# Value units and quarters of x loaded first, tile 0's values ahead of its forget columns

## The diff under test

The loads begin with a quarter of x and the first value unit, then take turns: a quarter of x, the next value unit; the forget units follow. ScalarE and VectorE split in the same order. TensorE makes both value blocks of tile 0 together, k step by k step as the units come, and then the four forget columns; the sums of tile 0 are spread behind column 0, the factors behind column 1, the sums of tile 1 behind column 3. On ScalarE both value copies of tile 0 come ahead of the root of tile 1. On VectorE two scales of tile 0 move behind the first sum of squares of tile 1 and into its low parts. In tile 1 the first flip of tile 0's keys moves from behind column 1 to behind column 2, the second from behind column 2 to behind column 3; the spread of tile 2's sums follows it, then value block 0, and only then the update of the state by tile 0, then value block 1.

```diff
--- before.py
+++ after.py
@@ -79,6 +79,7 @@
 
 
 CHUNKS = (slice(0, KD // 2), slice(KD // 2, KD))
+PAIRS = [slice(k, k + 2) for k in range(0, KD, 2)]
 
 
 FIRST_BANKS = (0, 1, 4, 5)
@@ -106,6 +107,14 @@
 def col_f(n, h):
 
     return COL_F_OWN + h if n == OWN else COL_F + n * NH + h
+
+
+def turn(u):
+
+    return (u - RES_I) % RESIDENT
+
+
+FIRST_UNITS = [(RES_I + n) % RESIDENT for n in range(RESIDENT)]
 
 
 def parity(ap):
@@ -275,7 +284,7 @@
     par_in, ident_here, consts_in, out_sent = sem("par_in"), sem("ident_here"), sem("consts_in"), sem("out_sent")
     x_here = [sem("x_here0"), sem("x_here1")]
     unit0_first = sem("unit0_first")
-    x_first = [sem(f"x_first{i}") for i in range(len(CHUNKS))]
+    x_first = [sem(f"x_first{i}") for i in range(len(PAIRS))]
     first_hi_made, first_lo_made = sem("first_hi_made"), sem("first_lo_made")
     hx_hi_made, hx_lo_made = sem("hx_hi_made"), sem("hx_lo_made")
     first_sig, tok_inv_made = sem("first_sig"), sem("tok_inv_made")
@@ -330,10 +339,9 @@
 
     def place_of(u):
 
-        if u < RAW:
-            return raw[u], raw_in[u], 16
         if u < RESIDENT:
-            return staged[u - RAW], staged_in[u - RAW], 16
+            n = turn(u)
+            return (raw[n], raw_in[n], 16) if n < RAW else (staged[n - RAW], staged_in[n - RAW], 16)
         m = u - RESIDENT
         return raw[m % RAW], raw_in[m % RAW], 16 * (m // RAW + 2)
 
@@ -376,7 +384,7 @@
     def _(sp):
         def load_first(i):
 
-            sp.dma_start(x_early[:, CHUNKS[i], :], x_t[0, :, CHUNKS[i], :]).then_inc(x_first[i], 16)
+            sp.dma_start(x_early[:, PAIRS[i], :], x_t[0, :, PAIRS[i], :]).then_inc(x_first[i], 16)
 
         def load_x(n):
 
@@ -394,15 +402,17 @@
 
         sp.dma_start(params[:, :], par).then_inc(par_in, 16)
         load_first(0)
-        sp.dma_start(raw[0][:, CHUNKS[0], :], w_units[0][:, CHUNKS[0], :]).then_inc(unit0_first, 16)
-        sp.dma_start(raw[0][:, CHUNKS[1], :], w_units[0][:, CHUNKS[1], :]).then_inc(raw_in[0], 16)
-        load_first(1)
-        for u in range(1, 5):
+        sp.dma_start(raw[0][:, CHUNKS[0], :], w_units[RES_I][:, CHUNKS[0], :]).then_inc(unit0_first, 16)
+        sp.dma_start(raw[0][:, CHUNKS[1], :], w_units[RES_I][:, CHUNKS[1], :]).then_inc(raw_in[0], 16)
+        for i in range(1, len(PAIRS)):
+            load_first(i)
+            load_unit(FIRST_UNITS[i])
+        for u in FIRST_UNITS[4:6]:
             load_unit(u)
         consts = ((ident[:, :], ident_in), (gm_w[:, :, :], gm_wt), (lnb_row[:, :], ln_b.broadcast_to([P, NH * P])),
                   (bs_row[:, :], gm_bs.broadcast_to([P, NH * P])), (masks[:, :], masks_in))
         sp.dma_start(*consts[0]).then_inc(ident_here, 16)
-        for u in range(5, RESIDENT):
+        for u in FIRST_UNITS[6:]:
             load_unit(u)
         load_x(1)
         for dst, src in consts[1:]:
@@ -453,7 +463,7 @@
 
         def first_hi(n, k):
 
-            act.wait_ge(x_here[n] if n else x_first[k // (KD // 2)], 16)
+            act.wait_ge(x_here[n] if n else x_first[k // 2], 16)
             act.activation(h_hi[:, k, half(n)], x_of(n)[:, k, :], ACT.Copy, scale=par_col(C_MIXN + k)).then_inc(hx_hi_made, 1)
 
         def square(n):
@@ -536,33 +546,33 @@
         act.activation(lower[:, 1, :], lower[:, 0, :], ACT.Exp).then_inc(exp_made, 1)
 
         act.wait_ge(par_in, 16)
-        for k in range(4):
+        for k in range(2):
             first_hi(0, k)
         act.wait_ge(unit0_first, 16)
-        act.activation(res_hi[0][:, CHUNKS[0], :], raw[0][:, CHUNKS[0], :], ACT.Copy).then_inc(first_hi_made, 1)
+        act.activation(res_hi[RES_I][:, CHUNKS[0], :], raw[0][:, CHUNKS[0], :], ACT.Copy).then_inc(first_hi_made, 1)
         act.wait_ge(raw_in[0], 16)
-        act.activation(res_hi[0][:, CHUNKS[1], :], raw[0][:, CHUNKS[1], :], ACT.Copy).then_inc(hi_made, 1)
-        for k in range(4, KD):
-            first_hi(0, k)
-        split_hi(1)
-        split_hi(2)
+        act.activation(res_hi[RES_I][:, CHUNKS[1], :], raw[0][:, CHUNKS[1], :], ACT.Copy).then_inc(hi_made, 1)
+        for n in range(1, NH):
+            first_hi(0, 2 * n)
+            first_hi(0, 2 * n + 1)
+            split_hi(FIRST_UNITS[n])
         square(0)
-        for u in range(3, 7):
+        for u in FIRST_UNITS[4:7]:
             split_hi(u)
         root(0)
-        split_hi(7)
+        split_hi(FIRST_UNITS[7])
         first_inverse(0)
         square(1)
         for k in range(KD):
             first_hi(1, k)
+        values(0, 0)
+        values(0, 1)
         root(1)
-        values(0, 0)
         sigmoids(0, 0)
         sigmoids(0, 1)
         first_inverse(1)
         sigmoids(0, 2)
         sigmoids(0, 3)
-        values(0, 1)
         square(2)
         keys_copy(0, 0)
 
@@ -759,7 +769,7 @@
 
         def split_lo(u):
 
-            dve.wait_ge(hi_made, u + 1)
+            dve.wait_ge(hi_made, (turn(u) if u < RESIDENT else u) + 1)
             m = u - RESIDENT
             if m == 0:
                 dve.wait_ge(lo_made, RESIDENT)
@@ -890,27 +900,31 @@
         dve.wait_ge(zeroed, 3)
         def first_unit(ks, made, lo):
             dve.wait_ge(made, 1)
-            dve.tensor_tensor(res_lo[0][:, ks, :], raw[0][:, ks, :], res_hi[0][:, ks, :].bitcast(F32), ALU.subtract).then_inc(lo, 1)
-
-        for k in range(4):
+            dve.tensor_tensor(res_lo[RES_I][:, ks, :], raw[0][:, ks, :], res_hi[RES_I][:, ks, :].bitcast(F32),
+                              ALU.subtract).then_inc(lo, 1)
+
+        for k in range(2):
             first_lo(0, k)
         first_unit(CHUNKS[0], first_hi_made, first_lo_made)
         first_unit(CHUNKS[1], hi_made, lo_made)
-        for k in range(4, KD):
-            first_lo(0, k)
-        split_lo(1)
-        split_lo(2)
+        for n in range(1, NH):
+            first_lo(0, 2 * n)
+            first_lo(0, 2 * n + 1)
+            split_lo(FIRST_UNITS[n])
+        split_lo(FIRST_UNITS[4])
         sum_squares(0)
-        split_lo(3)
-        split_lo(4)
+        for u in FIRST_UNITS[5:7]:
+            split_lo(u)
         dve.wait_ge(ident_here, 16)
         first_factors(0)
-        for u in range(5, RESIDENT):
-            split_lo(u)
-        for h in range(NH):
-            first_scale(0, h)
+        split_lo(FIRST_UNITS[7])
+        first_scale(0, 0)
+        first_scale(0, 1)
         sum_squares(1)
+        first_scale(0, 2)
         for k in range(KD):
+            if k == KD // 2:
+                first_scale(0, 3)
             first_lo(1, k)
         first_factors(1)
         for h in range(2):
@@ -1329,46 +1343,28 @@
             b = c % 2 if n else FIRST_BANKS[h]
             if n:
                 bank_free(c)
-            if n or h:
-                pe.wait_ge(hi_made, RES_F + h + 1)
-            if n == 0 and h == 0:
-
-                hi, lo = res_hi[RES_F], res_lo[RES_F]
-                for k in range(KD):
-                    if k == 0:
-                        pe.wait_ge(first_hi_made, 1)
-                    if k == KD // 2:
-                        pe.wait_ge(hi_made, 1)
-                    pe.wait_ge(hx_hi_made, k + 1)
-                    pe.matmul(bank[0][:, 0:T], hi[:, k, :], h_hi[:, k, half(0)], start=k == 0, stop=False)
-                    pe.wait_ge(hx_lo_made, k + 1)
-                    pe.matmul(bank[0][:, 0:T], hi[:, k, :], h_lo[:, k, half(0)], start=False, stop=False)
-                    if k == 1:
-                        pe.wait_ge(first_lo_made, 1)
-                    if k == KD // 2:
-                        pe.wait_ge(lo_made, RES_F + 1)
-                    for j in range(k + 1) if k == 1 else (k,) if k else ():
-                        mm = pe.matmul(bank[0][:, 0:T], lo[:, j, :], h_hi[:, j, half(0)], start=False, stop=j == KD - 1)
-                mm.then_inc(col_done, 1)
-                return
+            pe.wait_ge(hi_made, turn(RES_F + h) + 1)
             three(bank[b][:, 0:T], res_hi[RES_F + h], res_lo[RES_F + h], lambda k: h_hi[:, k, half(n)],
-                  lambda k: h_lo[:, k, half(n)], range(KD), wait_lo=RES_F + h + 1,
+                  lambda k: h_lo[:, k, half(n)], range(KD), wait_lo=turn(RES_F + h) + 1,
                   ready=input_ready(n) if h == 0 else None, between=between).then_inc(col_done, 1)
 
         def first_values():
 
-            dst = bank[2][:, :]
             for k in range(KD):
                 u, cols = RES_I + k // 2, slice(k % 2 * NH, (k % 2 + 1) * NH)
-                pe.wait_ge(hi_made, u + 1)
-                pe.matmul(dst, h_hi[:, k, 0:P], res_hi[u][:, cols, :], start=k == 0, stop=False)
-                pe.matmul(dst, h_lo[:, k, 0:P], res_hi[u][:, cols, :], start=False, stop=False)
-            first_factors(0)
-            for k in range(KD):
-                u, cols = RES_I + k // 2, slice(k % 2 * NH, (k % 2 + 1) * NH)
-                pe.wait_ge(lo_made, u + 1)
-                mm = pe.matmul(dst, h_hi[:, k, 0:P], res_lo[u][:, cols, :], start=False, stop=k == KD - 1)
```

(40 more changed lines are left out.)

## What the kernel has to compute

```python
def reference(x, ...):                       # one layer, D = 1024, 2048 tokens
    h = _rmsnorm(x, mix_norm[l])
    z = h @ w_in[l]
    u, v, q, f, i, og, gates = _split_cols(z, IN_SIZES)
    a = _gmlp_branch(gelu(u), gelu(v), ...)  # 128-token blocks
    b = _hgrn2_branch(q, f, i, og, ...)      # linear recurrence over all earlier tokens
    y = sigmoid(gate_a) * (a @ w_br_gm[l]) + sigmoid(gate_b) * (b @ w_br_hg[l])
    x = x + y @ w_out[l]
    h = _rmsnorm(x, ffn_norm[l])
    x = x + _conv_ffn(h, w_up[l], conv_w[l], conv_b[l], w_down[l])
    return _rmsnorm(x, final_norm)

def _hgrn2_branch(q, f, i, og, lb, norm_g):
    forget = lb + (1.0 - lb) * sigmoid(f)
    k = (1.0 - lb) * sigmoid(-f)
    # chunkwise: state = decay * state + (k * later decays)^T v, with v = i
    ...
```

## Baseline

| | before |
|---|---|
| time, median of 3 runs | 569.66 us (569.57 to 569.7) |
| span of the profiled execution, slowest core | 569.0 us (cores 566.9 to 569.0) |
| PE busy | 559.4 us, 98% |
| DVE busy | 434.0 us, 76% |
| ACT busy | 311.5 us, 55% |
| chain that ended last | PE 89%, DMA 3%, DVE 2%, SPq 2%, ACT 1% |
| busy in 25 to 30 us, of 5.00 | PE 4.86, DVE 4.25, ACT 3.18 |
| busy in 30 to 35 us, of 5.00 | PE 5.00, DVE 4.93, ACT 4.38 |
| busy in 45 to 50 us, of 5.00 | PE 5.00, DVE 4.83, ACT 1.74 |
| granted TensorE clock, 0 to 200 us | 1.00 in every stretch |

### Its profile

How to read it: one execution, slowest core, us unless ns; L and a number is a source line. 1 busy time by engine, 2 the same in 40 slices (tenths; PEclk the granted TensorE clock), 3 DMA queues, 4 the chain that set the end, 5 groups by cost and what they waited for, 6 DMA issues and landing times.

```text
span 569.0 us, 10570 instructions; the slowest of 8 cores (566.9 to 569.0 us)
## 1 busy us (share of the span) xinstructions
PE 559.4 (98%) x4300; PEld 538.6 (95%) x4300; DVE 434.0 (76%) x777; ACT 311.5 (55%) x484; POOL 1.7 (0%) x8
## 2 busy tenths in 40 slices
PE   8999999999999999999999999999999999999995
PEld 8889989898998989989999999999999999999995
DVE  4699996886969385945848788889998888885652
ACT  4785646364553314445347564657776666657541
POOL 1000000000000000000000000000000000000000
PEclk9999999999999999999999999999999999999998
DMA  8962123030300003455323575654786655657741
GB/s 199 299 206 106 37 75 112 1 112 1 112 1 2 1 0 112 137 160 157 119 98 112 184 202 169 176 160 149 202 232 193 190 185 185 184 149 223 225 147 74
DMA packets 27056, 76.61 MB, mean 135 GB/s; under 512 B 2304, under 2 KB 9728, under 8 KB 27008
## 3 DMA queue, kind: packets, MB, share of 16 engines
q1 hardware_dynamic: 27008, 75.94, 44.4%
HBM read 74.88 MB, written 1.05 MB: 133 GB/s over the span
## 4 chain that ended last, share of the span: by engine, by line
PE 89%; DMA 3%; DVE 2%; SPq 2%; ACT 1%; issue 1%; DVEq 0%; ACTq 0%
PE bank L1278 22%; PE bank L1271 22%; PE bank L1272 21%; PE bank L1391 5%; PE bank L1392 5%; PE bank L1393 5%; DMA staged<-w_units 2%; PE bank L1427 2%; DMA raw<-w_units 1%; PE bank L1406 1%; PE bank L1485 1%; PE bank L1487 1%; PE bank L1486 1%; SPq L393 1%; PE bank L1501 1%
## 5 line engine op out<-in xcount | busy, mean ns | idle before, releaser
L767 DVE TENSOR_TENSOR w_lo<-raw,w_hi 128x1024 fp32r<-128x1024 f32 x116 | 141.4, 1222 | 63.3 <-ACT w_hi L447 62.7
L447 ACT ACTIVATE w_hi<-raw 128x1024 fp32r<-128x1024 f32 x116 | 122.5, 1057 | 71.8 <-PE bank L1278 38.6
L1271 PE MATMUL bank<-h_hi,w_hi 128*128 128x258 f32 x528 | 129.6, 283 | 0.0
L1272 PE MATMUL bank<-h_lo,w_hi 128*128 128x258 f32 x528 | 129.3, 282 | 0.0
L1272 PEld LDWEIGHTS bank<-h_lo,w_hi 128*128 128x128 f32 x528 | 99.6, 189 | 0.1
L1271 PEld LDWEIGHTS bank<-h_hi,w_hi 128*128 128x128 f32 x528 | 99.6, 189 | 0.1
L1278 PE MATMUL bank<-h_hi,w_lo 128*128 128x258 f32 x528 | 74.3, 283 | 0.0
L1278 PEld LDWEIGHTS bank<-h_hi,w_lo 128*128 128x128 f32 x528 | 68.0, 189 | 0.0
L1271 PE MATMUL bank<-h_hi,res_hi 128*128 128x256 f32 x248 | 59.1, 281 | 0.4 <-ACT res_hi L447 0.4
L1272 PE MATMUL bank<-h_lo,res_hi 128*128 128x256 f32 x248 | 58.0, 276 | 0.0
L1271 PEld LDWEIGHTS bank<-h_hi,res_hi 128*128 128x128 f32 x248 | 46.6, 188 | 0.7 <-ACT res_hi L447 0.6
(11 more groups left out here) (285 smaller groups left out, 1037.2 us busy)
## 6 DMA issues: line engine op xcount, KB each, us to landing
raw<-w_units SPq DMA_DIRECT2D x118, 512.0 KB, 4.3
x_in<-x_t SPq DMA_DIRECT2D x7, 1024.0 KB, 8.5
staged<-w_units SPq DMA_DIRECT2D x5, 512.0 KB, 12.8
x_early<-x_t SPq DMA_DIRECT2D x2, 512.0 KB, 7.5
out<-fin SPq DMA_DIRECT2D x4, 256.0 KB, 2.4
raw<-w_units SPq DMA_DIRECT2D x2, 256.0 KB, 6.5
masks<-masks_in SPq DMA_DIRECT2D x1, 512.0 KB, 13.0
gm_w<-gm_wt SPq DMA_DIRECT2D x1, 256.0 KB, 15.0
```

Of the source, the lines that this page charges most:

```text
L447: act.activation(dst[:, :, :], src[:, :, :], ACT.Copy).then_inc(hi_made, 1)
L767: dve.tensor_tensor(lo[:, :, :], place_of(u)[0][:, :, :], hi[:, :, :].bitcast(F32), ALU.subtract).then_inc(lo_made, 1)
L1271: pe.matmul(dst, hi[:, k, :], rhs_hi(k), start=first and n == 0, stop=False)
L1272: pe.matmul(dst, hi[:, k, :], rhs_lo(k), start=False, stop=False)
```

## Measured

Run time went up by 1.2%.

| | before | after |
|---|---|---|
| time, median | 569.68 us (569.57 to 569.87) | 576.48 us (576.21 to 578.12) |
| ratio to before | | 1.0117, 95% interval 1.0098 to 1.0136 |
| span of the profiled execution, slowest core | 569.0 us | 574.9 us |
| PE / DVE / ACT busy | 559.4 / 434.0 / 311.5 us | 562.6 / 434.5 / 311.5 us |
| mean granted clock of the cores | 0.995 to 0.997 | 0.990 to 0.996 |

The account below looks back on a forecast made before the run. VectorE was taken to bound about 25 to 65 us, TensorE the rest. Tile 2 starting 0.6 us later, 0.2 of it already lost to low parts, gave 0.4 us slower: 570.1 us, range 568.0 to 571.6.

Parts of the forecast that it names:

- TensorE saves 3 to 4 us of idle time in tile 0: Tile 0, under the loads: running both value blocks there was estimated to leave TensorE 3 to 4 us less idle before tile 1.
- VectorE comes 0 to 1 us earlier to tile 2's sum: VectorE's chain from tile 1's squares (31.05 us) to the sum's low part (50.45 us): 0 to 1 us earlier, 0.4 in the middle.
- the update of the state now lies behind the wait for tile 2's sum: Tile 1: TensorE waits until 50.5 us, then 12.0 us of values and flips plus 1.80 update; tile 2 starts 0.6 later.
- tile 2 starts no earlier than VectorE lets it: Start of tile 2 (63.72 us): low parts are written 62.18 to 64.53, so TensorE's savings count only as VectorE moves forward.

## Looking back

### Why the prediction was wrong

The main cause of the 6.8 us: TensorE spreads tile 0's norm factors late, at 31.44 us instead of 26.95 as a mean of the eight cores. ScalarE's copy of them, its squares of tile 1, VectorE's sums, low parts and factors of tile 1 and so TensorE's tile 1 all stand behind that in their queues. Of the 6.20 us by which tile 2 starts later, 4.49 are there at that moment. They add up from 1.6 us for both value blocks ahead of the forget columns (2.7 us more matmuls ahead of the sums, 1.1 us less between sums and factors), 1.9 us more waiting for the second unit, and 1.4 us that are mostly half rate behind that wait, less 0.4 us by which the first matmul came earlier. With x loaded in halves again and the rest of the change kept, the factors were 1.9 us late (28.85 us), so 2.6 of the 4.49 us hang on the pieces in which x is loaded.

With dummy matmuls in the wait for the second unit, tile 1 in its old order and ScalarE's squares of tile 1 ahead of its copy of the factors, all three at once, the way from these factors to tile 2 was as long as before (35.82 and 35.77 us, in part by chance, as the eight cores range from 35.2 to 37.3), and the kernel was still 0.69% slower (interval 0.42 to 0.97), with the factors 3.4 us late.

- That TensorE saves 3 to 4 us of idle time in tile 0: wrong, and the first step to fail. The prediction named no row for this idle time. TensorE's real work begins at 10.52 us as a mean, when the first unit is split, and four columns then ran until the sums at 22.59 us with 0.31 us of waiting for loads. All waits of 0.1 us or more from there to tile 2 add up to 0.6 us as a mean and 1.7 us on the slowest core, so 3 to 4 us were never there to save. The new order added one instead: 2.23 us of waiting for the second unit.

- That VectorE comes 0 to 1 us earlier to tile 2's sum: this is the step that failed worst. It came 5.5 us later (55.92 for 50.45 us on the slowest core). The prediction named the right chain (seventh unit, root, eighth split, factors, squares, sums), yet placed the factors by the arrival of the units and gave the work that TensorE now has ahead of them no price. They are placed by TensorE's own order: the sums stand behind 24 pairs of value matmuls and one forget column, 13.6 us of work (24 at 0.455 us, and 2.72), where it was four columns, 10.9 us. From the first matmul to the sums it took 18.09 us instead of 12.07: 2.7 us more work, 1.9 us more waiting for the second unit, and most of the remaining 1.4 us is half rate (with dummy matmuls in that wait, the clock at 1.00 and the gap 0.3 us longer, it took 16.82 us). Between the sums and the factors 1.1 us came back.

- The clock was not in the prediction at all. Behind the wait for the second unit it fell to 0.50 (1.2 GHz) on seven of eight cores, and pairs of value matmuls came 0.85 us apart instead of 0.455; behind the wait for tile 1's factors (2.15 us on every core) it fell again on two. With ten dummy matmuls in each of the two waits the clock was 1.00 on all cores, and the ratio went from 1.0117 to 1.0078. The one core of the changed kernel without a fall up to the columns of tile 0 still took 571.0 us, 3.6 more than the same core before. The Trainium skill describes this loss in "TensorE: Matmul & The Clock Gate", section "HAM oscillation — how this bites in real kernels": a clock that falls while TensorE waits for a load, so that the work behind it starts at half rate. This trace agrees in kind, with 0.50 behind 1.92 us of waiting on the slowest core, though there the work between two waits was shorter than the wait and here it is longer (3.0 us).

- That the new loads change only the order was taken for granted without a word, and it was wrong. With x in quarters the loads moved 2.05 MB in the first 12 us instead of 2.48; with x in halves again and the rest of the change kept it was 2.51 MB, the wait for the second unit was 0.90 us, and the ratio 1.0087. The two intervals overlap (1.0062 to 1.0113 against 1.0098 to 1.0136), so the time alone does not settle it; the bytes moved and the wait do, over eight cores. The Trainium skill, "DMA: Bandwidth & Descriptors", section "Bandwidth", gives small transfers a lower share of the peak, measured with transfers issued from GpSimd, and advises 1 MiB and more; the direction agrees here, with pieces of 256 KB issued from SyncE. Which part of the load path lost the time is not shown: the rows tell bytes and waits, and no run varied the size of the pieces alone: with halves their number and their order among the units change too.

- That the update of the state now lies behind the wait for tile 2's sum: right. With the new order of tile 1 alone on the kernel before, TensorE waits 0.90 to 1.28 us for the sum's low part and has the update behind it; from tile 2's sums to tile 2 it takes 13.83 us instead of 12.06, and the kernel is 1.2 us slower (ratio 1.0021, interval 1.0012 to 1.0031). The prediction had 0.6 us after 0.4 us of help from VectorE, so 1.0 without it; from tile 0's factors to tile 2 it measured 1.06 us.

- That tile 2 starts no earlier than VectorE lets it: true, but in the changed kernel the low parts of tile 2 are not what it waits for. On the slowest core they are written by 70.01 us and tile 2 starts at 70.30 without a wait; VectorE held TensorE earlier, at tile 1's factors (2.15 us) and at tile 2's sum (0.95 us). What is lost by then stays lost, as the prediction had it for the part behind tile 2: tile 2 starts 6.20 us later as a mean, and the span of the same executions is 6.0 us longer as a mean of the cores.

The rival cause that looked simplest, the place of the spread in TensorE's order alone, did not hold: with sums and factors each one column further ahead, the factors came 1.7 us earlier and nothing was gained (ratio 1.0111), since VectorE's scales, ahead of tile 1's sums in its queue, then waited 1.96 to 2.06 us for a column on all eight cores. What holds tile 1 is both together: factors and columns of tile 0 that come behind both value blocks. No run had the values between the columns in the old place with the new loads, so how the lateness of the factors splits between the order of the units and the order of TensorE is known only from the sums above, and no run shows it.

### What to carry to other kernels

Before filling an idle time, find it in the rows: from the first real matmul to the last of the stage, less the price of its matmuls. Ask of each block that is moved ahead what small result stands behind it and which queues on other engines hang on that; here a spread of 0.6 us carried ScalarE and VectorE with it. In a queue that runs in order, moving one link forward only helps until the next wait ahead of it, so follow each engine's order to its next wait. And see that the work of a first stage covers the next load: here a gap of about 2 us cost itself and then, on seven of eight cores, a stretch at half rate.

### What the runs showed of the hardware

- Behind waits of TensorE of 1.9 to 3.7 us the granted clock fell to 0.50 for a while on seven of eight cores (mean from 12 to 24 us 0.86 on six, 0.72 on the one that had waited 3.7); core 6 of the changed kernel, with a wait of 1.17 us, kept 1.00. Dummy matmuls of ones in the gap kept it at 1.00 on all eight.
- The length of a wait alone did not decide it. Behind the same 2.15 us ahead of tile 1's factors the clock fell on two of eight cores in the changed kernel and on none with tile 1's order put back; ahead of the second unit it fell behind 1.61 us on one core of one kernel and not behind 1.73 us on one core of another. Where it fell behind tile 1's factors, tile 2 came 1.3 to 1.5 us later.
- x of tile 0 in four pieces of 256 KB among units of 512 KB, in place of two of 512 KB, lowered what the loads of a core moved in 12 us from 2.51 to 2.05 MB (means of eight cores; the number and order of the pieces differ too).
- One chain between engines with no wait for a load in it was the same on every core to 0.01 us: 9.73 to 9.74 us from tile 0's factors to tile 1's in the changed kernel on all eight, while the places themselves were spread over 3.4 us (29.46 to 32.88).
